# A hybrid decoder step: the group norm of its state-space stage in place and in two halves, silu tails one slot later, gate steps two slots earlier

### Which function is being tuned?

```python
proj = h @ w_in
z, xBC, dt = jnp.split(proj, [B_DINNER, B_DINNER + B_CONV_DIM], axis=-1)
xBC, conv_new = _causal_dwconv(xBC, conv0, conv_w, conv_b)
xBC = jax.nn.silu(xBC.astype(F32))
...
dt = jax.nn.softplus(dt.astype(F32) + dt_bias.astype(F32))
A = -jnp.exp(A_log.astype(F32))
y, ssm_new = _ssd_chunk_scan(xs, dt, A, Bm, Cm, ssm0.astype(F32))
y = y + D_skip.astype(F32)[:, None] * xs
...
g = y * jax.nn.silu(z)
g = g.reshape(y.shape[:-1] + (B_GROUPS, B_DINNER // B_GROUPS))
g = g * lax.rsqrt(jnp.mean(g * g, axis=-1, keepdims=True) + EPS)
return g.reshape(y.shape) * w          # then @ w_out
```

### Which lines change?

The norm scales its tiles in place in `b_io` and not into the work buffer, all its scalings before its subtractions; in groups 2 to 7 tiles 0 and 1 are done in slot 0 and tiles 2 and 3 in slot 2, around the split of the front half. The last two norms stay whole. For even groups with output chunks, these move to slots 3, 5, 7 and 9. The tanh and silu of a convolved slot come in the next slot, behind its front half. Each gate step comes two slots earlier, and the gate columns come after slot 8.

```diff
-def in_place(j):
-    return j + j // 2
-def with_out(j):
-    return j in (1, 3, 5, 7)
+NORM_SLOTS = {0: (0, 1), 2: (2, 3)}
+OUT_SLOTS = ((3, 5, 7, 9), (1, 3, 5, 7))
+def in_place(p, j):
+    return j + sum(t < j for t in OUT_SLOTS[p])
+def with_out(p, j):
+    return j in OUT_SLOTS[p]
...
 # TensorE, b_group
-                    elif j == 9:
+                    elif j == 8:
                         gate_columns_b()
...
 # ScalarE
             def split(c, cols=CH):
+                split_front(c)
+                split_back(c, cols)
...
-                if j == 5:
+                if j == 3:
...
             def b_group(u, p, c, mixed, outs=False):
                 for j in range(10):
-                    split(c.plus((in_place(j) if outs else j) + 2))
+                    cj = c.plus(in_place(p, j) if outs else j)
+                    split_front(cj.plus(2))
+                    if j > 0:
+                        b_tanh_of(u, j - 1)
+                    if u.base > 1:
+                        b_norm_tiles(u.plus(-2), p, NORM_SLOTS.get(j, ()))
+                    split_back(cj.plus(2))
                     b_first_tap(u, p, j)
...
-                    if j == 0 and (u.terms or u.base > 1):
-                        b_norm_tiles(u.plus(-2), p)
-                    if not (outs and with_out(j)):
-                        b_tanh_of(u, j)
...
 # VectorE
-            def b_norm_tiles(u, p):
-                for k in range(4):
-                    n = u.times(4).plus(k)
-                    if k > 1:
-                        wait(dve, b_glo, n.plus(-1))
-                    STT(work[:, k % 2, :], b_io[:, p, 6 + k, :], b_normw[:, n.value, 0:1], b_r[:], ALU.mult,
-                        ALU.mult).then_inc(b_gn, 1)
-                    wait(dve, b_ghi, n.plus(1))
+            def b_norm_scale(u, p, tiles=range(4)):
+                for k in tiles:
+                    tile = b_io[:, p, 6 + k, :]
+                    STT(tile, tile, b_normw[:, u.times(4).plus(k).value, 0:1], b_r[:], ALU.mult, ALU.mult).then_inc(b_gn, 1)
+            def b_norm_low(u, p, tiles=range(4)):
+                for k in tiles:
+                    wait(dve, b_ghi, u.times(4).plus(k + 1))
                     t = b_place(u.base) + k
-                    TT(b_out_lo[:, t, :], work[:, k % 2, :], b_out_hi[:, t, :].bitcast(F32),
+                    TT(b_out_lo[:, t, :], b_io[:, p, 6 + k, :], b_out_hi[:, t, :].bitcast(F32),
                        ALU.subtract).then_inc(b_glo, 1)
...
+                    normed = NORM_SLOTS.get(j, ()) if u.base > 1 else ()
+                    b_norm_scale(u.plus(-2), p, normed)
                     front(cj.plus(2))
+                    if j > 0:
+                        b_silu_of(u, p, j - 1)
+                    b_norm_low(u.plus(-2), p, normed)
                     b_take(u, p, cj.plus(1), (N_BIN + 10 * p + j) % 4 if outs is None else 2 + j % 2, j)
...
-                    if j == 0 and (u.terms or u.base > 1):
-                        b_norm_tiles(u.plus(-2), p)
```

More of the change, by code:

```diff
@@ L409, in _ @@
                 for j in range(10):
-                    load(c.plus(in_place(j)), d["wb_in"][40 + 10 * n + B_SLOTS[j]], CH)
-                    if with_out(j):
-                        load(c.plus(in_place(j) + 1), d["wb_out"][4 * n + j // 2], CH)
+                    load(c.plus(in_place(n % 2, j)), d["wb_in"][40 + 10 * n + B_SLOTS[j]], CH)
+                    if with_out(n % 2, j):
+                        load(c.plus(in_place(n % 2, j) + 1), d["wb_out"][4 * n + OUT_SLOTS[n % 2].index(j)], CH)
             b_out(Count(2), Count(C_BIN + 96))
@@ L697, in b_group @@
                         wait(pe, proj_taken, u.times(10).plus(EA_BIN + j - 1))
-                        gemm(c.plus(in_place(j)), 2 + j % 2, hn_hi, hn_lo, range(KT))
+                        gemm(c.plus(in_place(p, j)), 2 + j % 2, hn_hi, hn_lo, range(KT))
                         if j == 1:
                             wait(pe, proj_taken, u.times(10).plus(EA_BIN))
-                        if with_out(j):
+                        if with_out(p, j):
+                            place = OUT_SLOTS[p].index(j)
                             first, second = b_place(u.base - 3 - u.base % 2), b_place(u.base - 2 - u.base % 2)
@@ L704, in b_group @@
                             for e in range(2):
-                                wait(pe, res_added, outs.plus(j - 1 + e - 1))
-                                gemm(c.plus(in_place(j) + 1), e, *b_out, tiles, at=8 * e, done=e == 1,
+                                wait(pe, res_added, outs.plus(2 * place + e - 1))
+                                gemm(c.plus(in_place(p, j) + 1), e, *b_out, tiles, at=8 * e, done=e == 1,
                                      each=(lambda k: wait(pe, b_glo, u.times(4).plus(-8 + max(k - 3, 0))))
-                                     if j == 1 and e == 0 and u.base % 2 == 0 else None)
+                                     if place == 0 and e == 0 and p == 0 else None)
                     else:
@@ L762, in split, with split_front @@
             def split(c, cols=CH):
+                split_front(c)
+                split_back(c, cols)
+            def split_front(c):
                 wait(act, raw_landed[c.base % 2], c.half().plus(1).times(16))
@@ L766, in split, with split_back @@
                 A(w_hi[:, c.base % 2, 0:FRONT], w_raw[:, c.base % 2, 0:FRONT], ACT.Copy).then_inc(w_high, 1)
+            def split_back(c, cols=CH):
                 wait(act, chunk_done, c.plus(-1))
@@ L993, in gates_b @@
                     A(b_rows[0:64, 2, :], b_tmp[:, 0, :], ACT.Exp, scale=-1.0).then_inc(gb_exp, 1)
-                if j == 6:
+                if j == 4:
                     act.wait_ge(gb_onep, 1)
                     A(b_tmp[:, 1, :], b_tmp[:, 0, :], ACT.Ln).then_inc(gb_ln, 1)
-                if j == 8:
+                if j == 6:
                     act.wait_ge(gb_logs, 1)
@@ L1086, in b_norm_root, with b_norm_tiles @@
                 A(b_r[:], b_r[:], ACT.Sqrt).then_inc(b_groot, 1)
-            def b_norm_tiles(u, p):
-                for k in range(4):
+            def b_norm_tiles(u, p, tiles=range(4)):
+                for k in tiles:
                     wait(act, b_gn, u.times(4).plus(k + 1))
-                    A(b_out_hi[:, b_place(u.base) + k, :], work[:, k % 2, :], ACT.Copy).then_inc(b_ghi, 1)
+                    A(b_out_hi[:, b_place(u.base) + k, :], b_io[:, p, 6 + k, :], ACT.Copy).then_inc(b_ghi, 1)
             def b_group(u, p, c, mixed, outs=False):
                 for j in range(10):
-                    split(c.plus((in_place(j) if outs else j) + 2))
+                    cj = c.plus(in_place(p, j) if outs else j)
[5 more added lines that the diff above has]
+                    split_back(cj.plus(2))
                     b_first_tap(u, p, j)
-                    if outs and with_out(j):
-                        b_tanh_of(u, j)
-                        split(c.plus(in_place(j) + 3))
+                    if outs and with_out(p, j):
+                        split(cj.plus(3))
                     if mixed is not None and j < 9:
                         b_mix(mixed, 1 - p, j + 1)
-                    if j == 0 and (u.terms or u.base > 1):
-                        b_norm_tiles(u.plus(-2), p)
-                    if not (outs and with_out(j)):
-                        b_tanh_of(u, j)
                     if mixed is None:
                         gates_b(j)
-                if mixed is None:
-                    gate_columns_b()
-                else:
+                        if j == 8:
+                            gate_columns_b()
+                if mixed is not None:
                     b_norm_root(mixed)
@@ L1498, in gates_b @@
                     own.link(V.tensor_tensor_scan(brow(0), seg_keep[:], brow(4), 0.0, ALU.mult, ALU.add))
-                if j == 9:
+                if j == 7:
                     dve.wait_ge(gb_high, 1)
@@ L1504, in gates_b @@
                        b_ea4[:, 0, SL - 1:TS:SL].unsqueeze(1).to_broadcast([64, 64, NB]), ALU.mult).then_inc(gb_spread, 1)
-                if j == 7:
+                if j == 5:
                     own.link(TS_(b_rows[0:64, 2, 0:TP], b_rows[0:64, 0, 0:TP], -1.0, b_rows[0:64, 0, TP - 1:TP], ALU.mult, ALU.add))
@@ L1534, in b_post, with b_silu_of @@
                     STT(out, pad[:, 3:BP], w(3), out, ALU.mult, ALU.add).then_inc(b_conved, 1)
+                else:
+                    wait(dve, b_ztanh, u.times(4).plus(j - 6 + 1))
+                    STT(b_io[:, p, j, :], b_th[:, 0:T], 1.0, b_io[:, p, j, :], ALU.add, ALU.mult).then_inc(b_zready, 1)
+            def b_silu_of(u, p, slot):
+                j = B_SLOTS[slot]
+                n = u.times(6).plus(j)
+                if j < 6:
                     wait(dve, b_tanh, n.plus(1))
@@ L1538, in b_post @@
                         ALU.mult).then_inc(b_silu, 1)
-                else:
-                    wait(dve, b_ztanh, u.times(4).plus(j - 6 + 1))
```

(18 more changed lines are left out.)

### What did one profiled run look like?

One profiled execution on the slowest core, in us unless ns is written; L12 is line 12 of the kernel. 1 busy time (PEld: TensorE's weight loads), 2 busy tenths in 40 slices (PEclk: granted clock), 3 DMA queues, 4 the chain that ended last, 5 costly groups with the idle time before them and its releaser, 6 DMA issues.

```text
span 3142.9 us, 63919 instructions
## 1 busy us (share of the span) xinstructions
PE 3070.6 (98%) x23196; PEld 3013.1 (96%) x23196; DVE 2178.5 (69%) x3617; ACT 1447.2 (46%) x2222; POOL 572.7 (18%) x1144
## 2 busy tenths in 40 slices
PE   7999999999999999998999999999999999999997
PEld 7999999999999999998889999999899999999997
DVE  7666667777546776567888888877777764677754
ACT  5443335444434444444454444444454443444443
POOL 2111112111001111112334332333311100011111
PEclk9999999999999999999999999999999999999998
DMA  6454544444454444554556555655444444544453
GB/s 217 151 191 159 193 162 167 167 160 166 154 172 169 168 160 150 166 198 158 186 180 220 205 192 192 219 197 185 171 168 161 161 156 165 174 167 166 148 166 141
DMA packets 92274, 545.95 MB, mean 174 GB/s; under 512 B 11784, under 2 KB 12624, under 8 KB 45024
## 3 DMA queue, kind: packets, MB, share of 16 engines
q1 hardware_dynamic: 72736, 466.98, 42.9%
q0 software_dynamic: 19392, 76.98, 6.6%
HBM read 510.92 MB, written 32.99 MB: 173 GB/s over the span
## 4 chain that ended last, share of the span: by engine, by line
PE 85%; DVE 9%; issue 2%; ACT 2%; DMA 1%; POOL 0%; POOLq 0%; DVEq 0%; SPq 0%; ACTq 0%
PE ps L432 27%; PE ps L434 27%; PE ps L433 27%; PE ps L441 5%; DVE w_lo L1140 2%; DVE b_out_lo L1626 1%; DVE b_u L1534 1%; DVE b_u L1532 0%; DVE work L1622 0%; DVE b_u L1530 0%; ACT b_out_hi L1091 0%; ACT w_hi L766 0%; PE ps L462 0%; DVE hn_lo L1171 0%; DMA b_s<-b_s_in 0%
## 5 line engine op out<-in xcount | busy, mean ns | idle before, releaser
L432 PE MATMUL ps<-hn_hi,w_hi 128*128 128x288 f32 x4896 | 1464.9, 299 | 18.7 <-DVE hn_lo L1171 10.7
L433 PE MATMUL ps<-hn_lo,w_hi 128*128 128x288 f32 x4896 | 1449.4, 296 | 0.0
L434 PE MATMUL ps<-hn_hi,w_lo 128*128 128x288 f32 x4896 | 1444.8, 295 | 0.0
L1140 DVE TENSOR_TENSOR w_lo<-w_raw,w_hi 128x1024 fp32r<-128x1024 f32 x960 | 1121.8, 1180 | 377.2 <-ACT w_hi L766 296.1
L432 PEld LDWEIGHTS ps<-hn_hi,w_hi 128*128 128x128 f32 x4896 | 922.8, 188 | 29.3 <-issue 24.9
L434 PEld LDWEIGHTS ps<-hn_hi,w_lo 128*128 128x128 f32 x4896 | 926.8, 189 | 0.0
L433 PEld LDWEIGHTS ps<-hn_lo,w_hi 128*128 128x128 f32 x4896 | 924.4, 189 | 1.2
L766 ACT ACTIVATE w_hi<-w_raw 128x1024 fp32r<-128x1024 f32 x480 | 507.6, 1057 | 491.8 <-PE ps L434 462.0
L768 ACT ACTIVATE w_hi<-w_raw 128x1024 fp32r<-128x1024 f32 (+1 forms) x480 | 444.4, 926 | 435.2 <-PE ps L434 421.1
L433 PE MATMUL ps<-act_lo,w_hi 128*128 128x288 f32 x1408 | 415.4, 295 | 0.0
L434 PE MATMUL ps<-act_hi,w_lo 128*128 128x288 f32 x1408 | 415.0, 295 | 0.0
(11 more groups left out here) (289 smaller groups left out, 3229.2 us busy)
## 6 DMA issues: line engine op xcount, KB each, us to landing
w_raw<-wf_up_in SPq DMA_DIRECT2D x176, 1024.0 KB, 4.8
w_raw<-wf_down_in SPq DMA_DIRECT2D x128, 704.0 KB, 4.1
w_raw<-wb_in_in SPq DMA_DIRECT2D x80, 1024.0 KB, 4.9
w_raw<-wa_in_in SPq DMA_DIRECT2D x47, 1024.0 KB, 4.8
w_raw<-wb_out_in SPq DMA_DIRECT2D x32, 1024.0 KB, 5.0
w_raw<-wa_out_in SPq DMA_DIRECT2D x16, 1024.0 KB, 4.8
b_sT<-b_sT_in POOLq DMA_DIRECT2D x32, 512.0 KB, 4.5
b_s<-b_s_in POOLq DMA_DIRECT2D x32, 512.0 KB, 3.8
```

The costliest lines, as they stand in the source:

```text
L432: nc.tensor.matmul(out, w_hi[:, s, col], hi[:, t, :], start=first and k == 0, stop=False)
L433: nc.tensor.matmul(out, w_hi[:, s, col], lo[:, t, :], start=False, stop=False)
L434: m = nc.tensor.matmul(out, w_lo[:, s, col], hi[:, t, :], start=False, stop=end)
L1140: TT(w_lo[:, s, cols], w_raw[:, s, cols], w_hi[:, s, cols].bitcast(F32), ALU.subtract).then_inc(w_low, 1)
```

### How fast was the old version?

| What | Value |
|---|---|
| time, median of 3 runs | 3146.23 us (3145.1 to 3147.34) |
| span of the profiled execution | 3142.9 us |
| TensorE (PE) busy | 3070.6 us, 98% |
| VectorE (DVE) busy | 2178.5 us, 69% |
| ScalarE (ACT) busy | 1447.2 us, 46% |
| GpSimd (POOL) busy | 572.7 us, 18% |

### Did it help?

New time over old: 0.9848, so faster.

The changed kernel takes 3099.16 us (median of 4 runs, 3098.6 to 3099.44) against 3145.66 us for the kernel before on the same chip: ratio 0.9848, 95% interval 0.9837 to 0.986. That is 46.5 us less, twice the 23 us forecast.

The account below looks back on a forecast made before the run. TensorE was taken to bound nearly the whole kernel, so only its waits in the state-space stage could be won back: 12, 1, 5 and 5 us sum to 23 us, giving 3123 us, range 3113 to 3137.

Parts of the forecast that it names:

- Groups 2 and 3: State-space stage, slot 0: less norm and no silu wait bring decay weights some 4.5 us earlier; together 12 us saved.
- Group 1: State-space stage, group without a norm there: 1 us saved from the silu tails.
- Gates: TensorE's wait for the gates shrinks from 5.0 us to about 1, with a little clock behind it: 5 us.
- All the rest: Small decay-weight waits in groups 4 to 6 and 4.3 us for norm tiles: 5 us saved.
- The clock: TensorE's half clock after waits: included in the 12 us for groups 2 and 3, a little in the gates' 5 us.
- The rival, slower: Output groups: late tanh delays silus and takes, half a microsecond in 40 slots; about 3155 us, chance 0.04.
- Halving and output slots: Slot 0 keeps about 1.8 us of norm; slot 2 gains 1.8 us, which the steady slots should absorb.

Follow-up runs that it names:

- the base of those runs: The changed kernel with all four tiles of the norm in slot 0 and output chunks in slots 1, 3, 5 and 7 for all groups: 3099.28 us.

### Why the prediction had the cause right and the size wrong

**Main cause of the measured outcome.** In the state-space stage TensorE sets the pace. It stood idle for 34.9 us before and 7.6 us after, before nearly all of it in wait for VectorE; most of this waiting was followed by matmuls at 1.2 GHz in place of 2.4 (the clock column at 0.50), and with the waits gone its busy time for the same matmuls fell by 18.8 us. Together that is the stage's 46.1 us, and the kernel's 46.5. VectorE got ready earlier not by doing less (691.4 us busy before, 691.6 after) but by no longer idling for ScalarE within a slot: before, it idled 25.5 us ahead of the 48 silus and 16.4 us ahead of the norm's 32 subtractions, after 0.0 at both. Putting back one part at a time cost 17.8 us for the silu tails, 17.5 us for the norm and 7.1 us for the gate steps; the sum, 42.4, is most of the 49.1 us that lay between the kernel before and the base of those runs (3148.39 and 3099.28 us).

**Direction, range, and the step that failed.** Faster was forecast with 0.88, and came, by the mechanism that was named: TensorE waits for a VectorE that idles for ScalarE. The time forecast was 3123 us, 3113 to 3137; 3099.2 lies below it. What failed is the sum. It counted the silu tails at 1 us, in one group, where they alone were worth 17.8 us over five groups, and it left most of the slow clock behind the waits out, 18.8 us of the whole. Term by term, with the part that is idle time and the part that is busy time:

- *Groups 2 and 3, forecast 12 us: measured 16.4* (177.4 to 161.0 us). The forecast took the decay weights to come some 4.5 us earlier in each group (its own rows, 5.6 - 1.8 + 0.53 us, give 4.3), so part of the waits would have stayed. Both waits, 4.9 and 6.1 us, went altogether: 11.0 us of idle time, and 5.4 us of busy time with it. The norm's second half made no new wait in slot 2.
- *Group 1, 1 us: measured 3.3,* 1.7 of it one wait and 1.6 busy time. This is the term that went furthest astray in kind. The silu tails were counted in this group alone. They act in every group, and putting them back alone cost 17.8 us, nearly all of it in groups 1 to 4 and 6.
- *Gates, 5 us: measured 9.0 in group 0.* The forecast had the wait of 5.0 us shrink to 1. It went altogether, as did one of 1.3 us for the gate rows, and busy time fell by 2.8 us. With the gate steps alone at their old slots, group 0 took 6.3 us more, 3.6 of it a wait and 2.7 the slow clock behind it; with the silu tails alone put back it took under 1 us more, with both put back 9. So the rest of this gain needs both parts.
- *All the rest, 5 us: measured 17.3* (3.9, 1.9, 1.8, 3.3 in groups 4 to 7 and 6.4 at the end). Here half of the miss lies. The waits that the forecast named here, for decay weights in groups 4 to 6 and for norm tiles, came to 8.2 us in the trace before; it counted 5 and no slow clock. Idle time fell by 8.3 us, among it a wait of 1.7 us in group 7 that the forecast left out, and busy time by 9.0. Group 5 of the kernel before, 107.9 us, was taken for a group with nothing to win back; 1.9 us of it was a wait for the decay weights, and without it the group takes 105.9.

**The clock.** The prediction named the half clock after a wait but gave it only a small share of the terms for groups 2 and 3 and the gates; it was 18.8 of 46.1 us. The windows view, cut to the stretches of the stage at a clock of 0.50, gives for the kernel before the sum of eight stretches, and for the changed one a single stretch:

```profile
sum 47.79, PE 41.37 PEld 36.76 DVE 30.05 ACT 19.39 POOL 12.55; mean PE 5.17 PEld 4.59 DVE 3.76 ACT 2.42 POOL 1.57
...
2175.73:2182.56 6.83, 5.49 (x24) 4.14 (x25) 3.55 (x6) 1.29 (x3) 3.05 (x1) 0.50 0.43 154
```

TensorE was busy at half clock for 41.4 us before and 5.5 us after; half of the difference is 17.9 us, against 18.8 us of busy time saved. The Trainium skill's page "TensorE: Matmul & The Clock Gate" (section "HAM oscillation — how this bites in real kernels") prices this as the time spent throttled times (1 - 1.2/2.4). This trace agrees: by the whole 47.8 and 6.8 us at half clock that is 23.9 us before and 3.4 us after, 20.5 less, of which some 2.6 us fell into time in which TensorE was idle anyway. The end of the stage shows how short waits led to it. The kernel before, around the first of the two whole norms there:

```profile
2149.50:2156.00 6.50, 3.91 (x23) 2.85 (x21) 4.27 (x9) 1.78 (x4) 0.00 (x0) 0.87 0.26 107
2156.00:2163.00 7.00, 7.00 (x35) 7.00 (x36) 4.04 (x7) 3.53 (x8) 0.00 (x0) 0.63 0.01 2
```

and the changed kernel at the same place:

```profile
2110.00:2116.00 6.00, 4.50 (x36) 4.22 (x35) 3.97 (x9) 2.79 (x5) 0.00 (x0) 1.00 0.29 120
2116.00:2123.00 7.00, 7.00 (x57) 6.93 (x55) 4.66 (x8) 3.74 (x9) 1.89 (x1) 1.00 0.36 119
```

Tile by tile, the norm fed TensorE a tile every 1.4 us, and it stood idle for 2.6 of 6.5 us; in the next 7 us, fully busy, it started 35 matmuls at a mean clock of 0.63. Batched, it idled once, 1.5 us, kept 1.00 and started 57. TensorE's waits for the norm's low parts (`b_out_lo`) fell there from 2.8 to 1.5 us, but the stretch to the end of the stage shortened by 6.4: 1.3 of idle time and 5.1 of busy time.

**The rival, slower.** Named was that the tanh, now behind a front half that waits for TensorE, would make silus and takes late in the output groups. It did not: VectorE's idle time before the 48 silus is 0.0 us, and TensorE is busy for all of the 105.92 us of group 5, so whatever delay there is costs it nothing. Nor was it true that these groups had nothing to win back: groups 4 to 7 gave 10.9 us.

**Halving and output slots.** The prediction took the norm's split into slots 0 and 2 as part of what frees slot 0. With all four tiles in slot 0, in place, batched and around the front half, the kernel took 3099.28 us, the same. What mattered was the batch: with the same four tiles batched at the norm's old place it took 3102.83 us, with the norm fully as before (tile by tile, through the work buffer) 3116.82.

### What carries over to other kernels?

Where one engine sets the pace and another hands it work through short exchanges with a third, count the idle time of the middle engine over the whole stage, not only in the slot with the visible wait: here, silu tails that idled half a microsecond at each of 48 places cost as much (17.8 us) as the norm done tile by tile (17.5 us). Split a read-modify chain over two engines into batches (all scalings, then all subtractions), and put each engine's second step behind other work that it has anyway. Price a wait of TensorE with the matmuls that run at the lower clock after it: over this stage that was two thirds as much again (18.8 beside 27.3 us).

### What did the runs show of the hardware that was not expected?

Short waits were enough to bring the clock down, but not each time. Two groups of the kernel before have one wait each, for the decay weights, and nearly the same one: 1.73 us in group 1 and 1.87 us in group 5. The rows show the wait, and the 8 us from 1.7 us behind its end (start, us; then length, busy us of PE, PEld, DVE, ACT and POOL, clock):

```profile
1490.29 0.96 PE L441 MATMUL ps<-b_dec,b_xdt 128*64 128x256 f32 x12 [1.73 <-DVE b_dec L1590]
1492.00:1500.00 8.00, 8.00 (x51) 8.00 (x50) 6.88 (x14) 3.40 (x7) 4.23 (x10) 0.79 0.56 205
...
1851.83 0.96 PE L441 MATMUL ps<-b_dec,b_xdt 128*64 128x256 f32 x12 [1.87 <-DVE b_dec L1590]
1853.60:1861.60 8.00, 8.00 (x63) 8.00 (x62) 6.85 (x13) 2.78 (x7) 5.44 (x9) 1.00 0.65 238
```

After the first the clock averaged 0.79 and 51 matmuls started in 8 us; after the second, slightly longer, it stayed at 1.00 and 63 started. Group 6, with a wait of 1.7 us, is like group 5; group 4, with 1.8 us in three waits, is like group 1 (clock 0.98 over the group). So the price of one wait cannot be read from its length alone; the clock column has to be looked at. What decides between the two was not looked into.

One VectorE instruction in slot 0 of group 3 is slow in both kernels, but not the same one. The kernel before (POOL, then DVE; start us, us):

```profile
1634.94 2.12 POOL L1871 TENSOR_TENSOR b_bm<-b_b,in_batch 96x1024 fp32r<-96x1024 f32 x1 [1.45 <-DVE b_b L1563]
1635.81 1.56 DVE L1626 TENSOR_TENSOR b_out_lo<-work,b_out_hi 128x288 fp32r<-128x288 f32 x1 [0.51 <-ACT b_out_hi L1091]
```

and the changed one:

```profile
1612.73 2.14 POOL L1895 TENSOR_TENSOR b_bm<-b_b,in_batch 96x1024 fp32r<-96x1024 f32 x1 [1.44 <-DVE b_b L1582]
...
1613.15 2.06 DVE L1546 SCALAR_TENSOR_TENSOR b_u<-b_pad,b_conv,b_u 128x312 f32<-128x312 f32 x1
```

The subtraction took 1.56 us where its like takes 0.46, and now a convolution step takes 2.06 where the ones around it take 0.54 and 0.55; each began while GpSimd's product of 2.1 us ran, and ended less than half a microsecond after it. The change moved this cost from one instruction to another and did not remove it. The Trainium skill's page "SBUF — State Buffer" (section "SBUF: two separate sides") says that VectorE and GpSimd share a pair of ports, and that of a VectorE instruction with two inputs in SBUF and a GpSimd instruction that reads SBUF, whichever starts first holds the pair for its whole instruction. Both pairs of rows are of that kind, and these rows agree; no run here took the GpSimd instruction away to show it.
